# GpSimd's slot bookkeeping in seven pieces, and decays of a gated recurrence by doubling in place

**Profiler page.** How to read it: one execution, slowest core, us unless ns; L and a number is a source line. 1 busy time by engine, 2 the same in 40 slices (tenths; PEclk the granted TensorE clock), 3 DMA queues, 4 the chain that set the end, 5 groups by cost and what they waited for, 6 DMA issues and landing times.

```text
span 644.1 us, 10044 instructions
## 1 busy us (share of the span) xinstructions
PE 611.5 (95%) x4008; PEld 517.4 (80%) x4008; DVE 504.9 (78%) x569; ACT 352.8 (55%) x358; POOL 167.2 (26%) x110
## 2 busy tenths in 40 slices
PE   8999999998999999998799699999999999999894
PEld 5999899998998886686588588888888888888651
DVE  5324347799967496888989769999999999999787
ACT  5538423322237441117077567777877778777742
POOL 0000604442032310000399502222111222200566
PEclk9999999999999999999799799999999999999997
DMA  9982211222622133099399999999999999998543
GB/s 283 378 337 68 66 66 66 68 66 66 193 73 102 51 122 105 21 332 394 121 410 407 361 337 372 404 419 416 414 402 407 408 414 415 407 406 306 171 142 138
DMA packets 49139, 163.19 MB, mean 253 GB/s; under 512 B 4486, under 2 KB 23770, under 8 KB 36812
## 3 DMA queue, kind: packets, MB, share of 16 engines
q1 hardware_dynamic: 42236, 137.22, 56.2%
q0 software_dynamic: 6864, 25.43, 10.6%
HBM read 142.68 MB, written 19.96 MB: 253 GB/s over the span
## 4 chain that ended last, share of the span: by engine, by line
PE 74%; DVE 9%; POOL 8%; ACT 4%; DMA 3%; issue 2%; SPq 1%; DVEq 0%; POOLq 0%
PE bank L2050 23%; PE bank L2062 12%; PE bank L1731 7%; PE bank L1732 7%; PE bank L1895 6%; PE bank L1724 4%; PE bank L2040 2%; PE bank L1774 2%; DMA FA<-x_by_token,ids 2%; PE bank L2158 1%; POOL FA L748 1%; PE bank L2072 1%; PE bank L2170 1%; DMA FA<-x_prompt 1%; PE bank L1695 1%
## 5 line engine op out<-in xcount | busy, mean ns | idle before, releaser
L1521 DVE TENSOR_TENSOR RA<-FA,RA 128x2048 fp32r<-128x2048 f32 x93 | 213.1, 2293 | 25.8 <-ACT RA L1018 25.2
L1018 ACT ACTIVATE RA<-FA 128x2048 fp32r<-128x2048 f32 x93 | 178.8, 1923 | 42.9 <-PE bank L2050 27.0
L2050 PE MATMUL bank<-RA 128*128 128x512 f32 x768 | 185.7, 397 | 1.4 <-DVE RA L1526 1.4
L2050 PEld LDWEIGHTS bank<-RA 128*128 128x128 f32 x768 | 141.6, 189 | 32.6 <-issue 2.4
L1731 PE MATMUL bank<-RA 128*128 128x272 f32 x432 | 109.2, 290 | 0.0
L1732 PE MATMUL bank<-RA 128*128 128x272 f32 x432 | 108.5, 288 | 0.0
L2062 PE MATMUL bank<-RA 128*128 128x512 f32 x384 | 89.9, 390 | 1.4 <-DVE RA L1531 1.4
L2062 PEld LDWEIGHTS bank<-RA 128*128 128x128 f32 x384 | 72.0, 188 | 16.5 <-DVE RA L1531 1.6
L1731 PEld LDWEIGHTS bank<-RA 128*128 128x128 f32 x432 | 81.5, 189 | 0.5 <-issue 0.2
L1732 PEld LDWEIGHTS bank<-RA 128*128 128x128 f32 x432 | 81.4, 188 | 0.0
L1163 DVE TENSOR_TENSOR RA<-FA,RA 128x2048 fp32r<-128x2048 f32 (+1 forms) x18 | 45.8, 2544 | 27.0 <-ACT RA L847 26.8
(11 more groups left out here) (293 smaller groups left out, 781.2 us busy)
## 6 DMA issues: line engine op xcount, KB each, us to landing
FA<-w_up SPq DMA_DIRECT2D x32, 1024.0 KB, 7.2
FA<-w_gate SPq DMA_DIRECT2D x32, 1024.0 KB, 7.1
FA<-w_down SPq DMA_DIRECT2D x32, 1024.0 KB, 7.8
FA<-w_in SPq DMA_DIRECT2D x13, 1024.0 KB, 5.0
y_by_slot<-FA POOLq DMA_DIRECT2D x14, 512.0 KB, 7.7
y_by_slot<-FA POOLq DMA_DIRECT2D x1, 5120.0 KB, 21.8
FA<-w_out SPq DMA_DIRECT2D x4, 1024.0 KB, 5.1
FA<-x_prompt SPq DMA_DIRECT2D x8, 256.0 KB, 5.1
```

Source lines behind the costliest of these rows:

```text
L1018: nc.scalar.activation(split[split_slot(bi, j)][0], raw[place], ACT.Copy).then_inc(m_hi, 1)
L1521: tt_(sl[1], raw[place], f(sl[0]), ALU.subtract).then_inc(m_lo, 1)
L2050: last = mm(out[:, :], xgT[par][x_][:, kt, :], w[w_][:, t, :], start=(kt == 0 and i == 0), stop=(kt == KT - 1 and i == 2))
```

**Old kernel.**

| what | value |
| --- | --- |
| time, median of 3 runs | 647.09 us (642.69 to 647.59) |
| the profiled execution | 645.92 us, span 644.1 us |
| TensorE busy | 611.5 us, 95% of the span |
| VectorE busy | 504.9 us, 78% |
| ScalarE busy | 352.8 us, 55% |
| GpSimd busy | 167.2 us, 26% |
| mixer's projection, with the levels | about 20 to 220 us |
| expert steps | about 320 to 605 us |
| longest wait of TensorE from 340 to 600 us, by the view of waits | 5.6 us, for a gather by token ids, at its transposes (line 2040) |

**Task.**

```python
qh = silu(q);  logf = log_sigmoid(fz);  kh = -expm1(logf)
# for each chunk of tokens and each head
b = cumsum(logf)
att[t, s] = sum_k qc[t, k] * exp(b[t, k] - b[s, k]) * kc[s, k]     # s <= t
o = (qc * exp(b)) @ S + att @ vc
S = exp(b_last) * S + (kc * exp(b_last - b)).T @ vc
# experts: each token goes to its top 2, weighted by its gates
for e in range(16):
    y = y + gates[:, e:e + 1] * ((silu(xt @ w_gate[e]) * (xt @ w_up[e])) @ w_down[e])
```

**Change tried.** The levels' decays are made from the gates: the gate is one sigmoid, and queries and keys are multiplied in place, level after level, by the products of the gates over the neighbouring half block, which double in place too, at the block ends only. The subtractions, exponentials, the logarithm and the scan are gone. In the expert stage, GpSimd's table and ordering are divided into seven pieces, one behind the gather and the store of each of seven steps. The transposes of the last block's gates, and their copies, move from behind step 2 to the last steps.

```diff
-        q, k, b = heads(Q0), heads(Q0 + H * T), heads(Q0 + 2 * H * T)
+        q, k = heads(Q0), heads(Q0 + H * T)
-        z = heads(Z0)
-        ex = [heads(E0), heads(E0 + H * T)]
+        gate = heads(E0 + H * T)
...
+        def ends(view, L, n):
+
+            w = view[:, :, 0:n].rearrange("p h (n s l) -> p h n s l", s=2, l=L)
+            return w[:, :, :, 0, L - 1:L], w[:, :, :, 1, L - 1:L]
...
-            def exponents(l):
-
-                L, n = 1 << l, T if l < SLEVELS else SEQ
-                if l >= 2:
-                    pool.wait_ge(s_p, H * l)
-                bl, br, mid = halves(b, L, n)
-                dl, dr, _ = halves(ex[l % 2], L, n)
-                mb = mid.broadcast_to(list(bl.shape))
-                nc.gpsimd.tensor_tensor(dr, br, mb, ALU.subtract)
-                nc.gpsimd.tensor_tensor(dl, mb, bl, ALU.subtract).then_inc(s_d, 1)
-
-            pool.wait_ge(s_b, H)
-            for l in range(LEVELS):
-                exponents(l)
-            pool.wait_ge(s_p, NP_LEVELS)
-            for (c0, c1, w) in ((0, SEQ, P), (SEQ, T, DS)):
-                bv = b[:, :, c0:c1].rearrange("p h (c t) -> p h c t", t=w)
-                dv = ex[0][:, :, c0:c1].rearrange("p h (c t) -> p h c t", t=w)
-                last = nc.gpsimd.tensor_tensor(dv, bv[:, :, :, w - 1:w].broadcast_to(list(bv.shape)), bv, ALU.subtract)
-            last.then_inc(s_d, 1)
...
                     plink(ptt(done_by[:, :, 0:n], done_by[:, :, 0:n], done_by[:, :, n:2 * n], ALU.add))
+
+            def overflow_experts():
+
                 plink(ptt(tf[:, 1:1 + NOV].unsqueeze(2), done_by[:, :, 0:1], done_by[:, :, 1:2], ALU.add))
                 plink(pts(tf[:, 1:1 + NOV], tf[:, 1:1 + NOV], float(E - 1), None, ALU.min))
                 nc.gpsimd.tensor_copy(itab[:, 0:1 + NOV], tf[:, 0:1 + NOV]).then_inc(s_slot, 3)
                 pool.wait_ge(s_slot, 3)
-            def order_slots():
-
-                plink(ptt(swap, top1, top2, ALU.subtract))
-                plink(pts(swap, swap, 0.0, None, ALU.is_lt))
+            def order_slots(which):
+
+                if which == 0:
+                    plink(ptt(swap, top1, top2, ALU.subtract))
+                    plink(pts(swap, swap, 0.0, None, ALU.is_lt))
                 swap2 = swap.unsqueeze(1).broadcast_to([P, 2, NTT])
                 pairs_of = lambda v: v.rearrange("p (n t) -> p n t", n=2)
-                for vals, lo_, hi_, scale in ((gw, gs_lo, gs_hi, 1.0 / ALPHA), (slot_f, slot_i[:, 0:NTT], blk[:, 0:NTT], 1.0)):
+                for vals, lo_, hi_, scale in ((gw, gs_lo, gs_hi, 1.0 / ALPHA), (slot_f, slot_i[:, 0:NTT], blk[:, 0:NTT], 1.0))[which:which + 1]:
                     plink(ptt(pairs_of(sort_a), pairs_of(vals), swap2, ALU.mult))
                     plink(ptt(sort_b, vals, sort_a, ALU.subtract))
                     plink(ptt(sort_b[:, 0:NTT], sort_b[:, 0:NTT], sort_a[:, NTT:2 * NTT], ALU.add))
                     plink(ptt(sort_b[:, NTT:2 * NTT], sort_b[:, NTT:2 * NTT], sort_a[:, 0:NTT], ALU.add))
                     plink(pts(lo_, sort_b[:, 0:NTT], scale, None, ALU.mult))
                     plink(pts(hi_, sort_b[:, NTT:2 * NTT], scale, None, ALU.mult))
-                nc.gpsimd.tensor_copy(slot_i[:, NTT:2 * NTT], blk[:, 0:NTT]).then_inc(s_sort, 1)
-                plink(pts(blk[:, NTT:2 * NTT], blk[:, 0:NTT], float((E - 1) * P), None, ALU.subtract))
-                for tt in range(NTT):
+                if which == 1:
+                    nc.gpsimd.tensor_copy(slot_i[:, NTT:2 * NTT], blk[:, 0:NTT]).then_inc(s_sort, 1)
+                    plink(pts(blk[:, NTT:2 * NTT], blk[:, 0:NTT], float((E - 1) * P), None, ALU.subtract))
+
+            def slot_matrices(tiles):
+
+                for tt in tiles:
                     last = pts(g_tok[:, tt, :], const[:, C_IO:C_IO + P], blk[:, NTT + tt:NTT + tt + 1], gs_hi[:, tt:tt + 1],
                                ALU.is_equal, ALU.mult)
-                last.then_inc(s_sort, 1)
-
-            overflow_table()
-            order_slots()
+                if tiles[-1] == NTT - 1:
+                    last.then_inc(s_sort, 1)
+
             y_slot = yg_dram.rearrange("(b p) n -> b p n", p=P)
...
             for bi in range(2, E):
                 step(bi, bi % 2)
+                if bi == 2:
+                    overflow_table()
+                if bi == 3:
+                    overflow_experts()
+                if bi in (4, 5):
+                    order_slots(bi - 4)
+                if bi in (6, 7, 8):
+                    slot_matrices(((0, 1), (2, 3), (4,))[bi - 6])
             pool.wait_ge(s_sort, 1)
...
                     if kind == "f":
                         for src, c in cols:
-                            nc.scalar.activation(z[:, h, c], src, ACT.Copy)
+                            nc.scalar.activation(gate[:, h, c], src, ACT.Sigmoid)
                         for src, c in cols:
                             last = nc.scalar.activation(k[:, h, c], src, ACT.Sigmoid, scale=-1.0)
                         last.then_inc(s_eva, 1)
...
-                if o == 4:
-                    act.wait_ge(s_abs, 1)
-                    link(nc.scalar.activation(ex[0][:, :, :], ex[0][:, :, :], ACT.Exp, scale=-1.0))
-                    nc.scalar.activation(ex[0][:, :, :], ex[0][:, :, :], ACT.Ln, bias=1.0).then_inc(s_lnf, 1)
-                l = o - FIRST_LEVEL_STEP
-                if 0 <= l < LEVELS:
-                    act.wait_ge(s_d, l + 1)
-                    n = T if l < SLEVELS else SEQ
-                    nc.scalar.activation(ex[l % 2][:, :, 0:n], ex[l % 2][:, :, 0:n], ACT.Exp).then_inc(s_e, 1)
...
-                    act.wait_ge(s_p, H * LEVELS)
-                    nc.scalar.activation(ex[1][:, :, :], b[:, :, :], ACT.Exp).then_inc(s_e, 1)
-                    act.wait_ge(s_d, LEVELS + 1)
-                    nc.scalar.activation(ex[0][:, :, :], ex[0][:, :, :], ACT.Exp).then_inc(s_e, 1)
                     act.wait_ge(s_evd, len(dve_tiles))
...
             step(2, 0)
-            act.wait_ge(s_gtt, 1)
-            nc.scalar.activation(g_last[:, 0:SEQ], bank[7][:, :], ACT.Copy).then_inc(s_gc, 1)
             with act.Fori(0, (E - 4) // RING) as i:
                 for s in range(3, 3 + RING):
                     step(RING * i + s, s % 2, s, i)
-            act.wait_ge(s_gtt, 2)
-            nc.scalar.activation(g_last[:, SEQ:T], bank[7][:, 0:NS], ACT.Copy).then_inc(s_gc, 1)
+            act.wait_ge(s_gtt, 1)
+            nc.scalar.activation(g_last[:, 0:SEQ], bank[7][:, :], ACT.Copy).then_inc(s_gc, 1)
...
             step(E - 1, 1)
             mhi(E, 3)
             h_hi(E - 1)
+            act.wait_ge(s_gtt, 2)
+            nc.scalar.activation(g_last[:, SEQ:T], bank[7][:, 0:NS], ACT.Copy).then_inc(s_gc, 1)
             nc.scalar.activation(shift[:, 0:1], eps_ln, ACT.Sqrt)
...
             def decayed(l):
-                L, n = 1 << l, T if l < SLEVELS else SEQ
-                dve.wait_ge(s_e, l + 1)
-                dl, dr, _ = halves(ex[l % 2], L, n)
+                if l == 0:
+                    tt_(q[:, :, :], q[:, :, :], gate[:, :, :], ALU.mult).then_inc(s_z, 1)
+                    dve.wait_ge(s_z, 1)
+                    return
+                L, n = 1 << (l - 1), T if l <= SLEVELS else SEQ
+                gl, gr = ends(gate, L, n)
                 _, qr, _ = halves(q, L, n)
                 kl, _, _ = halves(k, L, n)
-                tt_(dr, dr, qr, ALU.mult)
-                tt_(dl, dl, kl, ALU.mult).then_inc(s_z, 1)
+                last_q = tt_(qr, qr, gl.broadcast_to(list(qr.shape)), ALU.mult)
+                last_k = tt_(kl, kl, gr.broadcast_to(list(kl.shape)), ALU.mult)
+                if l == LEVELS:
+                    last_q.then_inc(s_qx, 1)
+                    last_k.then_inc(s_kx, 1)
+                    dve.wait_ge(s_kx, 1)
+                else:
+                    last_k.then_inc(s_z, 1)
+                    dve.wait_ge(s_z, l + 1)
+                tt_(gr, gr, gl, ALU.mult).then_inc(s_gt, 1)
+                dve.wait_ge(s_gt, l)
...
-                if o_ == 3:
-                    dve.wait_ge(s_eva, 4)
-                    stt(ex[0][:, :, :], z[:, :, :], -1.0, z[:, :, :], ALU.mult, ALU.max).then_inc(s_abs, 1)
-                if o_ == 4:
-
-
-                    dve.wait_ge(s_lnf, 1)
-                    link(stt(z[:, :, :], z[:, :, :], 0.0, ex[0][:, :, :], ALU.min, ALU.subtract))
-                    for h in range(H):
-                        nc.vector.tensor_tensor_scan(b[:, h, :], reset, z[:, h, :], 0.0, ALU.mult, ALU.add).then_inc(s_b, 1)
-                    dve.wait_ge(s_b, H)
...
                 if o_ == NCH - 1:
-                    dve.wait_ge(s_e, LEVELS + 1)
-                    tt_(q[:, :, :], q[:, :, :], ex[1][:, :, :], ALU.mult).then_inc(s_qx, 1)
-                    nc.vector.tensor_copy(p_decay, ex[1][:, :, P - 1:SEQ:P])
-                    link(nc.vector.tensor_copy(s0_decay.rearrange("p (b h) -> p h b", h=H), ex[1][:, :, SEQ + DS - 1:T:DS]))
```

(41 more changed lines are left out.)

**Effect.** The edit saved 1.3% of the run time.

| what | value |
| --- | --- |
| changed kernel, median of 6 runs | 638.5 us (637.13 to 640.9) |
| kernel before, median of 6 runs | 646.72 us (642.69 to 647.84) |
| ratio, with its 95% interval | 0.9871 (0.9839 to 0.9902): 8.2 us faster |
| span of the profiled execution | 636.3 us, 644.1 before |
| TensorE / VectorE / ScalarE / GpSimd busy | 611.0 / 482.9 / 326.0 / 129.5 us |

The intervals overlap; the smaller number rests on more runs (9 of the changed kernel, 20 of before).

A forecast was written before the change was run, and what follows sets the result against it. TensorE was taken as the limit in the expert stage, with GpSimd delaying one gather; 7.3 us there plus 3.0 us in the mixer gave 10.3 us off 647.09, so 636.8 us, range 632 to 642.

The forecast's parts named there:

- TensorE's first wait in the mixer: Mixer, 60 to 80 us: TensorE's idle 1.6 us, while ScalarE waited for the first exponents ahead of its evacuations, should vanish.
- its two products of 1.14 us: Mixer, 140 to 160 us: VectorE keeps these each level, adds a short third on block ends; 0.7 of 2.0 us idle returns.
- 0.7 us at the last level: Mixer's last level: ScalarE no longer holds its evacuations back for GpSimd, which gains 0.7 us.
- the mixer's sum of 3.0 us: Mixer: the first wait, 0.7 us from 140 to 160 us and 0.7 us at the last level together give 3.0 us.
- The gather's term: Expert stage, expert 3's gather: 5.6 us waiting, 1.0 us slow transposes and 0.7 us slow matmuls go, 7.3 us.
- the 12 estimated: Expert stage: no piece of GpSimd's work longer than 12 us against a step of 18 us, so it fits behind gathers.
- The other side: Mixer: in-place products leave TensorE 2 us behind VectorE on seven levels, 14 us lost, 653.8 us; slower by over 1% 0.03.

**Why the prediction was right, and which term was off.**

The prediction was 636.8 us from 647.09, 7.3 us from the expert stage and 3.0 us from the mixer. Measured were 638.5 us against 646.72: within the range, 8.2 us of the 10.3 forecast. On a second chip the gain was 5.0 us (3.2 to 6.9), half of the forecast. That the first measurement came so close is in part luck: its six runs of the kernel before have a median 2.0 to 2.4 us above those of 20 and 29 later runs (644.69 and 644.37 us).

**The main cause.** The one part whose gain the times show by itself is the mixer's. With the decays by doubling alone the kernel took 641.22 us against 644.37, 3.0 us less (1.1 to 5.0). They take waits out of the mixer, and alike in every trace: TensorE waits 0.8 us for VectorE at the pairs of queries and keys where it waited 2.0, and no longer for ScalarE, where it waited 1.9. The other part, the pieces of GpSimd's work, takes away TensorE's wait for the gather of expert 3. In the profiled pair (one traced execution of each kernel) that was the larger part: between the transposes of experts 2 and 4, 43.55 us became 36.01. But that wait depends on the execution: 5.6 us in one trace of the kernel before, 3.0 us with the decays alone, none in a second trace of the kernel before. In the median the pieces alone brought nothing clear of noise: 645.3 us (ratio 1.001, 0.998 to 1.004), and 643.95 us (0.9982, 0.9951 to 1.0013) with the transposes of the last block's gates kept out of the last step. Added, the two halves make 2.4 to 4.2 us; with intervals as wide as these that doesn't contradict the 5.0 us of the second chip. The 8.2 us of the first measurement are not fully explained: its interval, 6.3 to 10.4 us, overlaps the other, and how often the wait occurred in those runs wasn't seen, as only one of them was traced.

**Step by step.**

- TensorE's first wait in the mixer, 1.6 us for evacuations that ScalarE held back behind the exponents, should vanish: right, it is gone.
- From 140 to 160 us VectorE would keep its two products of 1.14 us, the third would be a few tenths, with GpSimd quiet its copies and the splitting of weights would shorten by more, and 0.7 us would come back: right in kind. The products took 1.14 and 1.15 us, the third 0.40; one copy fell from 1.91 us beside GpSimd to 0.17, and TensorE's wait from 2.0 to 0.8 us. The splitting took 2.28 us in this stretch before and after; over 70 to 200 us it shortened from 3.00 to 2.29 us an instruction.
- 0.7 us at the last level, where ScalarE would no longer hold its evacuations back for GpSimd: right in kind, but too large. That wait was 0.3 us and went; two small waits for VectorE behind it stayed (0.5 us together before, 0.6 after). In all, the mixer's sum of 3.0 us stood at 2.6 us in the trace.
- The gather's term, 5.6 us of waiting with 1.7 us of slow work behind it: the mechanism was right, and shown again by putting all the work in one piece behind gather 3, where TensorE waited 12.4 us at expert 4 and the kernel took 657.4 us. The longest of the seven pieces took 8.5 us, within the 12 estimated. The trace's difference of 7.5 us fits the 7.3. **Its size as a term of the sum was the step that failed:** one execution's wait was taken for that of every run. The wait is where two strings meet that start at the first expert's transposes: GpSimd's piece with the gather, and TensorE's first three steps. Those steps took about 45 us in five traces and 47 to 49 in four, by a late gather 1 or a low clock. In the second trace of the kernel before they took 49.3 us; VectorE rested meanwhile, GpSimd's piece shortened from 35.5 to 27.3 us, and no wait was left. So there a delay at the start was hidden in the wait, and with the pieces there is no wait to hide it. That this accounts for the small gain of the pieces in the median rests on this one trace and isn't shown.
- The end of the kernel was left out. From the last expert's transposes to the end 59.9 us became 61.6 in the profiled pair. In the changed kernel TensorE waits there for the rows that VectorE scales, at line 2148 (view of waits, 575 to 645 us):

```profile
PE bank L2148 <- DVE FA L1604: 1.0, 1, 1.0
```

The five row gathers ahead of it took 11.5 us of GpSimd's time instead of 8.7, between VectorE's products. Over all traces they took 11.2 to 11.5 us in the four with the gates turned in the last step and 8.2 to 9.9 us in the five without. The stretch depends on the clock of the last down projection too, which took 5.7 to 5.8 us at a granted clock of 1.00, and 7.1 to 7.4 us in four traces at 0.77 to 0.79. At 1.00 the stretch took 59.9 us in two traces without the gates there and 60.8 to 61.7 in three with them; at the lower clock 61.5 us in three without and 62.4 in one with. So the traces put 0.9 to 1.8 us on the gates' move. The times don't show it: turning the gates at step 10 gave no better time (0.9937, 0.991 to 0.9964, on one chip; the change as it stands 0.9922, 0.9893 to 0.9951, on the other), and in the traces that costs 0.5 to 0.8 us between the transposes of experts 4 and 15.

The other side, TensorE falling 2 us behind on every level through the in-place products, did not come: the pairs wait 0.8 us in all.

GpSimd's instructions of 0.2 us that take 2.2 us beside VectorE's splitting fit what the Trainium skill's page "SBUF — State Buffer", section "Who interferes with whom", states: a VectorE instruction with two SBUF inputs contends with a GpSimd instruction that reads SBUF. The traces agree: the same instruction took 2.23 us beside a splitting, which reads two operands from SBUF, and 0.21 us where VectorE rested.

**What to carry to other kernels.**

A wait in one trace is a sample. Before its whole length goes into a sum, ask which two strings of work (two engines' sequences of instructions) meet there and what makes either longer; if a delay of the waiting engine also shortens the wait, the median gains less than the trace shows. A second trace of the unchanged kernel would have told more here than any reading of the first. Work on an engine that sends gathers belongs behind them, in pieces shorter than a step, also because its length depends on what VectorE does beside it.

**What was not expected of the hardware.**

The start of the expert stage differs between executions of one kernel. The view of windows of the changed kernel (stretch, length, busy us of TensorE, its weight loads, VectorE, ScalarE and GpSimd, granted clock, DMA share, GB/s), first trace, and then of the same kernel in the second:

```profile
312.00:318.00 6.00, 4.59 (x38) 3.47 (x37) 5.28 (x8) 1.08 (x2) 3.49 (x2) 0.90 0.16 29
318.00:322.00 4.00, 4.00 (x19) 3.12 (x18) 3.92 (x2) 1.91 (x1) 0.18 (x1) 1.00 0.96 385
```

```profile
312.00:318.00 6.00, 4.17 (x22) 3.32 (x23) 3.83 (x5) 1.08 (x2) 3.68 (x2) 0.51 0.23 67
318.00:322.00 4.00, 4.00 (x10) 3.12 (x10) 4.00 (x3) 0.00 (x0) 0.00 (x0) 0.50 0.99 399
```

In both TensorE had been idle for about a third of the router (3.4 and 3.6 of the 10 us from 302 to 312). The granted clock is 1.00 in one from 318 to 322 us and 0.50, the lower level of 1.2 GHz, in the other, and the second issued 10 matmuls where the first issued 19. In the first the clock had fallen earlier (0.54 from 306 to 310 us, after TensorE had idled 3.0 of the 4 us before; 1.00 in the second), and from 314 us on it was 1.00 again. By expert 2's transposes the second was 2.2 us later, though its mixer had ended within 0.2 us of the first. The Trainium skill's page "TensorE: Matmul & The Clock Gate", section "Part 1: The HAM clock gate", says that one kernel shows different numbers of slow matmuls from run to run; these traces agree. The gather of expert 1, too, differed: in the two traces of the kernel before it took 11.89 us to land in one and at most 8.5 in the other.
